# Six norms sum their squares on VectorE, last tiles fill two banks, and the expert choice is made column by column

### What is the reference?

```python
def rms_norm(x, g):
    x32 = x.astype(jnp.float32)
    y = x32 * lax.rsqrt(jnp.mean(x32 * x32, axis=-1, keepdims=True) + EPS)
    return (y * g.astype(jnp.float32)).astype(x.dtype)
...
def first_block(x, ...):
        h = rms_norm(x, norm1_g[l])
        proj = h @ w_in[l]
        ...
        x = x + mixed @ w_out[l]
        x = x + peer_ffn(rms_norm(x, norm2_g[l]), ...)
...
def peer_ffn(xn, w_q, keys1, keys2, u_tab, v_tab):
    ...
    v1, i1 = lax.top_k(s1, PEER_TOPK)
    v2, i2 = lax.top_k(s2, PEER_TOPK)
    cand = (v1[..., :, None] + v2[..., None, :]).reshape(T, PEER_HEADS, PEER_TOPK * PEER_TOPK)
    cidx = (i1[..., :, None] * PEER_NKEYS + i2[..., None, :]).reshape(...)
    sv, pos = lax.top_k(cand, PEER_TOPK)
    eidx = jnp.take_along_axis(cidx, pos, axis=-1)
    gw = jax.nn.softmax(sv, axis=-1)
    ...
def second_block(x, c, ctx, ...):             # layer 0: even_mixer, layer 1: short_conv_mixer
        ...
        x = x + gate_m[:, None, :] * y
        h = modulate(rms_norm_2(x, norm_ffn_w[layer]), shift_f, scale_f)
        x = x + gate_f[:, None, :] * conv_ffn(h, ...)
    return rms_norm_2(x, final_norm_w)
```

### What was edited?

At six norms (all but nc and l0) VectorE adds the squares of slices 0 to 5 into slice 0 with three additions (`sums`), so that TensorE's mean takes three slices instead of eight. The last tile ahead of n2, od, f1 and fin goes into two banks, one for each half (`last_two`), so that the residual and the square of its first half can start while TensorE works on the second. In the first tiles, the two products with the high part of a slice start on that part alone; the product with the low part waits for it. TensorE also gets products of the identity with itself, whose results nobody reads (`keep`): in the mean, ahead of the row, and ahead of the first tiles. In the choice, compare and multiply over 128 x 2048 become sixteen instructions over 128 x 128 that do both, one for each column; the sum stays.

```diff
...
@@ -393,6 +399,24 @@
                 last.then_inc(B.full(key, len(W.units)), 1)
                 W.done[i] = B.is_full(key)
+            def last_two(key, w, c, nk, x, need, between=iter(())):
+
+                for half in range(2):
+                    P = take((key, half))
+                    for k in range(0, nk, 8):
+                        n = min(8, nk - k)
+                        i, hi, lo = unit((key, half, k), w, c + half, k * 128, n * 128, 128)
+                        for q in range(n):
+                            need(k + q)
+                            last = product(P[:, 0:256], hi[:, q, :], lo[:, q, :], x[0][:, k + q, :], x[1][:, k + q, :],
+                                           k + q == 0, k + q == nk - 1)
+                        if k + n < nk:
+                            last.then_inc(W.used(i), 1)
+                        if half == 0 or (nk > 16 and k == 0):
+                            next(between, None)
+                    last.then_inc(B.full((key, half), len(W.units)), 1)
+                    W.done[i] = B.is_full((key, half))
+
             def quarters(key, w, c, xs=None):
                 P = take(key)
@@ -441,35 +465,49 @@
                 W.done[i] = B.is_full((key, len(xs) - 1))
                 yield
-            def mean(name, J, sq, ids=range(8)):
+            def keep(P, n, start=True):
+
+                for _ in range(n):
+                    mm(P[:, 256:384], ident, ident, start=start, stop=True, skip_group_check=True)
+
+            def mean(name, J, sq, ids=range(8), idle=0):
                 P = take((name, "stat"), ids)
-                for k in range(8):
-                    t.wait_ge(*step_of(name, "sq", k))
+                for k in (0, 6, 7) if name in SUMMED else range(8):
+                    t.wait_ge(*(step_of(name, "sq", k) if k or name not in SUMMED else summed(name)))
                     for tt in range(2):
                         last = mm(P[:, tt:tt + 1], sq[:, k, tt * 128:tt * 128 + 128], J[:, 0:1], start=k == 0 and tt == 0,
                                   stop=k == 7, skip_group_check=True)
+                    if k == 0:
+                        keep(P, idle, False)
                 last.then_inc(B.full((name, "stat"), len(W.units)), 1)
-            def row(name, ids=range(8)):
+            def row(name, ids=range(8), idle=0):
                 P = take((name, "row"), ids)
+                keep(P, idle)
                 t.wait_ge(S["rstd"], NORMS.index(name) + 1)
                 for tt in range(2):
                     last = mm(P[:, tt * 128:tt * 128 + 128], rstd[:, tt:tt + 1].to_broadcast([128, 128]), ident, start=True, stop=True)
                 last.then_inc(B.full((name, "row"), len(W.units)), 1)
             def stat(name, J, sq, ids=range(8)):
-                mean(name, J, sq, ids)
-                row(name, ids)
+                mean(name, J, sq, ids, 2)
+                row(name, ids, 3)
             def first_tiles(one, two, x, need, ids=range(8)):
                 P, Q = take(one[0], ids), take(two[0], ids)
                 u = [(o, *unit((key, half, 0), w, c + half, 0, 1024, 128)) for (key, w, c), half, o in
                      ((one, 0, P[:, 0:256]), (one, 1, P[:, 256:512]), (two, 0, Q[:, 0:256]))]
+                keep(P, 7)
                 for k in range(8):
-                    need(k)
+                    need_h, need_x = need
+                    need_h(k)
                     for n, (o, i, hi, lo) in enumerate(u):
-                        last = product(o, hi[:, k, :], lo[:, k, :], x[0][:, k, :], x[1][:, k, :], k == 0 and n != 1, k == 7, skip=True)
+                        mm(o, hi[:, k, :], x[0][:, k, :], start=k == 0 and n != 1, stop=False, skip_group_check=True)
+                        mm(o, lo[:, k, :], x[0][:, k, :], start=False, stop=False, skip_group_check=True)
+                    need_x(k)
+                    for n, (o, i, hi, lo) in enumerate(u):
+                        last = mm(o, hi[:, k, :], x[1][:, k, :], start=False, stop=k == 7, skip_group_check=True)
                         if k == 7 and n != 1:
                             last.then_inc(W.used(i), 1)
                         elif k == 7:
@@ -522,6 +560,9 @@
                     last.then_inc(B.full(("mod", l, c), len(W.units)), 1)
                     yield
+            def slices(name):
+                return tuple((lambda k, what=what: t.wait_ge(*step_of(name, what, k))) for what in ("h", "x"))
+
             def n1(k):
                 t.wait_ge(*step_of("n1", "x", k))
...
@@ -669,7 +710,7 @@
             def mixed(k):
                 t.wait_ge(S["mix_x"], k // 2 + 1)
             for i in range(4):
-                tile(("out", i), "w_out", 2 * i, 8, XA, mixed, between=mo)
+                (tile if i < 3 else last_two)(("out", i), "w_out", 2 * i, 8, XA, mixed, between=mo)
             W.mark("spill")
             stat("n2", J1024, sqo)
...
@@ -787,9 +828,13 @@
                     row("l0")
                 product(P[:, 256:512], hi[:, k, :], lo[:, k, :], XC[0][:, k, :], XC[1][:, k, :], k == 0, k == 7, skip=True)
             for k in range(8):
+                t.wait_ge(*step_of("l0", "h", k))
+                for n, (o, i, hi, lo) in enumerate(u):
+                    mm(o, hi[:, k, :], XA[0][:, k, :], start=k == 0 and n < 2, stop=False, skip_group_check=True)
+                    mm(o, lo[:, k, :], XA[0][:, k, :], start=False, stop=False, skip_group_check=True)
                 l0(k)
                 for n, (o, i, hi, lo) in enumerate(u):
-                    last = product(o, hi[:, k, :], lo[:, k, :], XA[0][:, k, :], XA[1][:, k, :], k == 0 and n < 2, k == 7, skip=True)
+                    last = mm(o, hi[:, k, :], XA[1][:, k, :], start=False, stop=k == 7, skip_group_check=True)
                     if k == 7:
                         if n == 1:
                             last.then_inc(W.used(i), 1)
...
@@ -1034,11 +1079,17 @@
                 put(sq[:, k, :], x[:, k, :], ACT.Square).then_inc(S["norm_sq"], 1)
             def residual(name, i, key, x, sq):
-                halves(B.units[key] + AHEAD)
-                a.wait_ge(S["res"], RES[name] + i + 1)
-                square(name, 2 * i, x, sq)
-                a.wait_ge(*B.is_empty(key))
-                square(name, 2 * i + 1, x, sq)
+                if i == 3 and (key, 0) in B.units:
+                    for half in range(2):
+                        halves(max(B.units[key, 1], B.units[key, half] + AHEAD))
+                        a.wait_ge(*B.is_empty((key, half)))
+                        square(name, 6 + half, x, sq)
+                else:
+                    halves(B.units[key] + AHEAD)
+                    a.wait_ge(S["res"], RES[name] + i + 1)
+                    square(name, 2 * i, x, sq)
+                    a.wait_ge(*B.is_empty(key))
+                    square(name, 2 * i + 1, x, sq)
             def root(name):
                 P = bank((name, "stat"))
...
@@ -1460,6 +1511,18 @@
                 lows(B.units[key] + AHEAD)
                 v.wait_ge(*B.is_full(key))
                 return B[key]
+
+            def sums(name, sq, i):
+
+                if i == 2:
+                    v.wait_ge(*step_of(name, "sq", 3))
+                    tt_(sq[:, 0:2], sq[:, 0:2], sq[:, 2:4], ALU.add).then_inc(own.up(), 1)
+                if i == 3:
+                    v.wait_ge(*step_of(name, "sq", 5))
+                    v.wait_ge(own.sem, own.n)
+                    tt_(sq[:, 0:2], sq[:, 0:2], sq[:, 4:6], ALU.add).then_inc(own.up(), 1)
+                    v.wait_ge(own.sem, own.n)
+                    tt_(sq[:, 0], sq[:, 0], sq[:, 1], ALU.add).then_inc(S["norm_sum"], 1)
             def rms(name):
                 lows(B.units[(name, "stat")] + AHEAD)
...
@@ -1714,12 +1779,17 @@
                     mixed_lo(i - 1)
             mixed_lo(3)
             for i in range(4):
-                beside_units(("out", i), 8)
-                P = bank(("out", i))
+                key = ("out", i)
+                if i < 3:
+                    beside_units(key, 8)
+                else:
+                    lows(W.at[key, 0, 0] + 1 + AHEAD)
+                    next(mo, None)
+                sums("n2", sqo, i)
                 for a in range(2):
-                    k = 2 * i + a
-                    tt_(xT[:, k, :], P[:, a * 256:a * 256 + 256], xT[:, k, :], ALU.add).then_inc(
-                        B.empty(("out", i)) if a else S["res"], 1)
+                    k, P = 2 * i + a, bank(key) if i < 3 else bank((key, a))
+                    tt_(xT[:, k, :], P[:, 256 * (a * (i < 3)):256 * (a * (i < 3)) + 256], xT[:, k, :], ALU.add).then_inc(
+                        B.empty((key, a)) if i == 3 else B.empty(key) if a else S["res"], 1)
             norm("n2", xT, lambda k: pc("norm2", k), hbuf, XA)
@@ -1768,11 +1838,12 @@
                 for tt in range(2):
                     for s, p in ((0, posh), (1, posl)):
                         v.wait_ge(own.sem, own.n)
```

(52 more changed lines are left out.)

### What does the profiler show before the change?

The page is one execution under the profiler, slowest core; times in us unless marked ns, Lnnn a source line. Parts: engine busy times, 40 slices in busy tenths (PEclk is TensorE's granted clock), DMA queues, the critical chain, the costliest instruction groups (busy, mean ns, idle before and its releaser), DMA issues.

```text
span 2190.7 us, 40299 instructions
## 1 busy us (share of the span) xinstructions
PE 2116.6 (97%) x16826; PEld 2041.8 (93%) x16826; DVE 1538.3 (70%) x2684; ACT 1125.6 (51%) x1741; POOL 274.6 (13%) x256
## 2 busy tenths in 40 slices
PE   8999999999999999999999999999998999999998
PEld 7888898899998999999999999998878999999998
DVE  6777588774996777877777676473456886766764
ACT  5566578544444666654444454562245553445553
POOL 0000000001889545410000000000000000000000
PEclk9999999999999999999999999999898999999999
DMA  5443433566555444446767676322014777554553
GB/s 195 159 134 109 132 125 118 184 226 223 188 186 164 145 145 145 136 164 240 241 233 279 226 248 235 110 92 92 29 35 165 249 240 246 197 193 154 184 173 116
DMA packets 104006, 375.43 MB, mean 171 GB/s; under 512 B 11537, under 2 KB 12177, under 8 KB 103185
## 3 DMA queue, kind: packets, MB, share of 16 engines
q1 hardware_dynamic: 103824, 372.86, 50.7%
HBM read 370.71 MB, written 2.10 MB: 170 GB/s over the span
## 4 chain that ended last, share of the span: by engine, by line
PE 84%; DVE 7%; ACT 4%; POOL 2%; DMA 2%; issue 1%; SPq 0%; DVEq 0%; ACTq 0%
PE ps L365 23%; PE ps L366 23%; PE ps L367 23%; PE ps L722 3%; DVE wl L1456 2%; POOL wl L2151 2%; PE ps L449 1%; PE ps L521 1%; ACT wh L1025 1%; PE ps L433 1%; PE ps L435 1%; PE ps L434 1%; PE ps L816 1%; DMA raw<-in_ada 1%; PE ps L835 1%
## 5 line engine op out<-in xcount | busy, mean ns | idle before, releaser
L365 PE MATMUL ps<-xah,wh 128*128 128x256 f32 x2944 | 844.4, 287 | 15.2 <-POOL wl L2151 5.3
L366 PE MATMUL ps<-xal,wh 128*128 128x256 f32 x2944 | 832.2, 283 | 0.0
L367 PE MATMUL ps<-xah,wl 128*128 128x256 f32 x2944 | 831.6, 282 | 0.0
L1456 DVE TENSOR_TENSOR wl<-raw,wh 128x1024 fp32r<-128x1024 f32 (+2 forms) x548 | 644.2, 1197 | 215.4 <-ACT wh L1025 214.3
L1025 ACT ACTIVATE wh<-raw 128x1024 fp32r<-128x1024 f32 (+1 forms) x608 | 620.9, 1036 | 325.6 <-PE ps L367 194.7
L365 PEld LDWEIGHTS ps<-xah,wh 128*128 128x128 f32 x2944 | 560.5, 190 | 27.6 <-issue 18.2
L366 PEld LDWEIGHTS ps<-xal,wh 128*128 128x128 f32 x2944 | 560.5, 190 | 0.6 <-issue 0.2
L367 PEld LDWEIGHTS ps<-xah,wl 128*128 128x128 f32 x2944 | 560.1, 190 | 0.0
L365 PE MATMUL ps<-hh,wh 128*128 128x256 f32 x1024 | 289.7, 283 | 9.9 <-DVE wl L1456 8.2
L366 PE MATMUL ps<-arenar,wh 128*128 128x256 f32 x1024 | 287.8, 281 | 0.0
L367 PE MATMUL ps<-hh,wl 128*128 128x256 f32 x1024 | 287.7, 281 | 0.0
(11 more groups left out here) (331 smaller groups left out, 2941.9 us busy)
## 6 DMA issues: line engine op xcount, KB each, us to landing
raw<-in_pu SPq DMA_DIRECT2D x128, 512.0 KB, 3.3
raw<-in_pv SPq DMA_DIRECT2D x128, 512.0 KB, 3.6
raw<-in_ada SPq DMA_DIRECT2D x96, 512.0 KB, 4.2
raw<-in_ff_up SPq DMA_DIRECT2D x88, 512.0 KB, 3.5
raw<-in_w_xbc SPq DMA_DIRECT2D x32, 512.0 KB, 3.3
raw<-in_ff_down SPq DMA_DIRECT2D x32, 512.0 KB, 3.9
raw<-in_w_z SPq DMA_DIRECT2D x16, 512.0 KB, 3.3
raw<-in_w_so SPq DMA_DIRECT2D x16, 512.0 KB, 4.3
```

The source lines that it names most:

```text
L365: mm(o, w0, x0, start=start, stop=False, skip_group_check=skip)
L366: mm(o, w0, x1, start=False, stop=False, skip_group_check=skip)
L367: return mm(o, w1, x0, start=False, stop=stop, skip_group_check=skip)
L1456: tt_(W.lo(i), W.raw(i), W.hi(i).bitcast(f32), ALU.subtract).then_inc(S["lowV"], 1)
```

### How fast was the old version?

| | |
|---|---|
| time, median of 3 runs | 2196.1 us |
| profiled execution, its own time | 2192.5 us |
| its span | 2190.7 us |
| TensorE busy, share of the span | 2116.6 us, 97% |
| VectorE busy | 1538.3 us, 70% |
| ScalarE busy | 1125.6 us, 51% |
| GpSimd busy | 274.6 us, 13% |
| granted TensorE clock, mean | 0.98 |
| compare L1771, multiply L1775, sum L1777: mean of one, four each | 4.39, 4.37, 2.29 us |
| TensorE's waits for GpSimd's low parts (L2151) | 5.3 us in 5 waits |

### What was predicted before the run?

Bounds: the chain through each norm, and GpSimd's weight splitting beside the choice of experts. Means 8 to 9 us, high products 3 and clock 4 made 15 us less; the choice lost 3: 2184 us, range 2173 to 2197.

### Did it help?

Run time stayed within half a per cent, down by 0.22%.

The changed kernel takes 2189.58 us (median of 16 runs, 2187.86 to 2193.51) against 2195.14 us before (16 runs beside it): a ratio of 0.9978, 95% interval 0.997 to 0.9985. It is 5.6 us faster, where 12 were forecast.

A forecast was written before the change was run, and what follows sets the result against it.

The forecast's parts named there:

- the mean at the norms: Six norms: fewer products and the last tile's first half finished early end the mean sooner, 8 to 9 us in all.
- what I took for 32: Norm before the second gated feed-forward: TensorE's 32 one-column products start at 1978.74 and need 4.46 us; six would replace them.
- the 2.8 forecast: Norm before the second gated feed-forward: the mean can end near 1980.4 instead of 1983.2, about 2.8 us less.
- od's row: Where ScalarE loads a table after the squares, the root waits until 1880.94 against 1881.62: about 1 us left to gain.
- The choice: Choice of experts: the 64 short instructions may take longer than the eight they replace; slack used up, 3 us lost on average.
- the row that I took it from: VectorE beside GpSimd: a cast following another at once took 2.50 us because a GpSimd subtraction got in between.
- its 20 us of slack: Behind the choice of experts: about 20 us of slack, estimated to be used up.
- a loss of 5 to 10 us: Choice of experts: 5 to 10 us lost unless VectorE keeps its turn against GpSimd, in which case 5 gained.
- High products first and the clock: First tiles: high products start some 0.5 us earlier at six places, 3 us; filling products restore the clock sooner, about 4.
- the 15 that I summed up: Norms and first tiles: shorter means, earlier high products and the clock brought back sooner, together 15 us less.

### Why the prediction had the direction right and the size wrong

The forecast was 12 us faster, 2184 us; measured were 5.6 us, 2189.58. The places (norms and choice) were right. Two terms were wrong, in opposite directions, so that the direction was in part luck: the choice won 3 us where 3 us of loss were forecast, and with that loss nothing would be left of the 5.6 us.

**Main cause: the mean at the norms, forecast 8 to 9 us sooner, ended 1.4 us later over the six norms.** I reasoned that with six products in place of what I took for 32 (they are 16), and half of the last tile finished early, the mean ends as soon as the last squares are there; that the squares themselves might come later I did not consider. That step failed at two of the norms whose last tile got two banks: n2, ahead of the choice of experts, and od, ahead of the second layer's mixer. From the last product of the tile ahead to the end of the mean it went from 3.47 to 6.90 us at n2 and from 3.47 to 5.14 us at od. At f1, the norm before the second gated feed-forward, whose rows I had read, 1.7 us came of the 2.8 forecast, and at the final norm 1.8 us.

I had counted the products that were taken away, and not looked at what the early half puts in ScalarE's line. At od it now stands for 4.00 us at the square of the first half, with the next weight units uncast behind it, and then casts three in a row without waiting for a load. Their low parts come late on VectorE, and the second half's addition comes behind those. With ScalarE casting the next units ahead of that square, nothing else changed, the kernel won 9.5 us over the kernel before (2184.80 against 2194.30 us), and the means ended at 4.96 us at n2 and 3.57 at od. With VectorE's low parts put first too it won 11.8 us (2182.97 against 2194.77), and with the last tiles in one bank again 11.2 us (2183.59 against 2194.77); the change as it was won 5.6 us (2189.58 against 2195.14). So 4 to 6 us of the forecast gain were lost to the order in which one engine takes up an early half. In the traces with and without casts and low parts first, 4.0 us lie in the means of n2, od and f1, and 1.8 us between the mean and the fourth unit at n2 and od; at n2 the clock from 487 to 488 us, 8.5 us after the tile ahead, was 1.00 with them first and 0.50 without.

The rest of that term was never there. With casts and low parts first the six means end 2.4 us sooner in sum, not 8 to 9: f1 2.6 us sooner, near the 2.8 forecast, the final norm 1.8 and n1, the first norm, 0.5, but n2 1.8, od 0.2 and f0, the norm before the first gated feed-forward, 0.6 us later than before the change. The forecast had gone from the rows of f1 and od to all six (od's row left 1881.62 - 1880.94 = 0.68 us where I wrote about 1), and had put VectorE's additions of the squares at nothing. At n2 they stand with 0.68 and 0.42 us ahead of the two low parts and the residual additions, and with the last tile in one bank the mean there still ended at 5.17 us. No run leaves out these additions alone, so that their share is read from the rows and not shown.

**The choice, forecast 3 us slower, won 3 us.** The mechanism was right: a two-input VectorE instruction and a GpSimd subtraction exclude each other, and the sixteen short instructions alternate with the subtractions. But the row that I took it from is a cast, which has one input: it started 0.14 us after a subtraction and ended 0.15 us after that one's end, and shows the exclusion of a cast. The two-input instructions show it in the changed kernel. Of the 64, 18 took 2.41 to 2.60 us, the others about 0.4; three groups of sixteen took about 14.6 us each and the last 10.27, where compare and multiply took 8.76; and the choice ended 18.7 us later, which used up its 20 us of slack. The step that failed was what follows from it for GpSimd. I took alternation for a loss of 5 to 10 us. But each turn of VectorE is now short, so GpSimd is held up 0.1 us instead of 2 us at a time (the longest subtraction took 2.55 us after and 4.47 before). Beside the choice its subtractions went from 3.14 us each, in a run of twenty, to about 2.45, and TensorE's 5.3 us of waits for their results vanished, for 1.9 us of a wait for the token lists. With the choice's edit alone the kernel went from 2194.77 to 2191.79 us. The Trainium skill, page "SBUF — State Buffer", section "Who interferes with whom", says that a VectorE instruction with two SBUF inputs contends with a GpSimd instruction that reads SBUF, and that the second to come is blocked in full until the first is done. The trace agrees: 2.5 us where the instruction waited out a subtraction, 0.4 us where it didn't, and the sum over 2048 elements, one input, took 2.29 us before and after.

**High products first and the clock, forecast 3 + 4 us, came to 5.8 us**, but more than half of it at one place. From the end of the mean to the first tiles' fourth unit, f1 went from 14.33 to 11.18 us, since TensorE's clock, which had been at 0.50 there, stayed at 1.00. At n1, n2, f0 and od the same stretch changed by +0.05 to -1.5 us: at the last three the clock was at 0.50 by the time that the filling products (the identity with itself) ahead of the first tiles began, and these delayed the first product: it came 1.1 to 1.5 us later after the mean than in the kernel before. Without the filling products the clock at f1 fell to 0.50 and its fourth unit came 2.4 us later, but the kernel took 2188.71 us, no more than with them.

With the order of the casts mended, the norms win 2194.77 - 2182.97 - 3.0 = 8.8 us, still short of the 15 that I summed up; what is missing lies in the means, as told above.

### What carries over to other kernels?

When a result is split so that half of it can be taken up early, look at where the early half enters each in-order queue: an engine that waits for it holds up everything behind it that was ready. When two engines exclude each other, ask which of them feeds the bottleneck: cutting the other one's instructions short can be a gain even where they take longer in sum. And a chain shortened at one engine wins only down to its next link, so price the next link at each place by that place's own rows, and put a price on the work that was moved to another engine.

### What did the runs show of the hardware?

Instructions of VectorE that are queued back to back, with no wait between them, don't keep their turn against GpSimd: of the 64 two-input instructions 18 took 2.41 to 2.60 us, and each of these ended about 0.25 us after a subtraction of about 2.4 us; the others took 0.4 us.

TensorE's clock at f1 hung on whether it had something to do in the gap: 1.00 with the filling products, 0.50 without them, with the mean ending at the same time (+2.57 us).

In code that the change doesn't touch, TensorE ran at 0.50 from 1252 to 1256 us of the profile after, and at 1.00 in the same work before; one stretch of each, before and after:

```profile
1254.00:1256.00 2.00, 2.00 (x20) 2.00 (x19) 0.06 (x1) 0.91 (x2) 0.00 (x0) 1.00 0.04 14
```

```profile
1254.00:1256.00 2.00, 2.00 (x12) 2.00 (x11) 0.00 (x0) 0.02 (x1) 0.00 (x0) 0.50 0.00 0
```

From the end of the tile ahead of nc to that ahead of l0, which holds this stretch, the kernel before and the one without filling products took 118.3 us, and the other five profiles, in all of which the clock fell there, 121.4 us. Whether the change brings this about is open: there is one profile of the kernel before, and the choice's edit alone, whose profile has the fall, won as much in the medians (3.0 us) as in its own stretch. It is one reason why a difference of two single profiles of these kernels (4.6 us of span) is not that of their medians (5.6 us).
